# A transformer trunk kernel whose opening is laid out anew, with the Toeplitz transfers issued half by ScalarE and half by GpSimd

## The chip, the cores and the metric

The kernel runs on one core of a Trainium2 chip as one launch. The metric is the device time of one execution in microseconds (us). The kernel before took 1409.36 us, the median of three runs (1405.4 to 1412.83).

## The reference, cut to what matters

The program computes a trunk of two layers on 512 tokens of 1024 channels. Each layer has a mixer and a squared-ReLU MLP, each behind an RMSNorm that is modulated by adaLN values. The change touches layer 0's first sub-layer alone:

```
m = (c @ ada_w + ada_b);  shift, scale, gate = split(m, 3)        # 1024 x 3072 weights per sub-layer
h = rmsnorm(x, norm_g) * (1 + scale) + shift
proj = h @ ab_w_in;  ua, ub = proj[:, :512], proj[:, 512:]
ya = pool_mixer(ua)   # four groups: mean over the last 2, 4, 8, 16 tokens, minus ua, then @ pool_w[g], * pool_scale
yb = s5_mixer(ub)     # 32 groups of 16 channels, 64 complex states each, then gelu and a sigmoid gate (glu_w)
x = x + (1 + gate) * (concat(ya, yb) @ ab_w_out)
```

Layer 1 (attention), both MLPs and the last norm are computed by code that the diff leaves as it is.

## The kernel before, in words

**Engines and order.** Each of the five engines has its own program, written by hand in the order in which it runs. They meet at semaphores. An engine takes its instructions in order, so whatever stands behind a waiting instruction waits too. The names of the engine blocks are `sp` (SyncE, issues most transfers), `pool` (GpSimd), `act` (ScalarE), `dve` (VectorE) and `pe` (TensorE).

**Products.** Activations lie transposed, channels on partitions, and 512 tokens are the columns. A float32 product is made of three products of the faster fp32r type (`product`, L1508): high x high, high x low, low x high. Weights come in slots of 1024 x 256 numbers (1 MB). `load(n)` fetches a slot into one of two raw buffers and waits for `lo_ready`. `prep(n)` is done twice: ScalarE makes the high part (L704), VectorE the low part (L1151). A slot gives two tiles of 24 products each. Slots 0 to 3 are `ab_w_in`, slot `GLU` is `glu_w`, then come four slots `AB_OUT` and the MLP.

**adaLN values.** `ada_w` of a sub-layer comes in 32 blocks of 128 x 768 (384 KB), eight for a "unit", a quarter of the values. Layer 0 has units 0 to 7, which are blocks 0 to 63. Before, the first 24 blocks (`ADA_EARLY`) land in a ring `ada_first` of 10 places, the others in a ring `ada_ring` of 3. TensorE works off blocks 0 to 7 (`ada_early`: six float32 products of one column each, twelve matmul instructions). VectorE works off all others, one `ada_step` (L981, L984) for each block, and TensorE sums each unit over partitions (`ada_sums`).

**State-space mixer.** Its sequence is cut into runs of 8 steps, 64 runs. From the parameters VectorE makes powers of the transition (`pw_re`, `pw_im`) and the products `f_re`, `f_im`; GpSimd makes `g_re`, `g_ni`. TensorE transposes `f` to `e_re`, `e_im` (eight groups, `mats_ps` 1 to 8), and multiplies `bd` by `g` to get the kernels `kr` (`mats_ps` 9 to 12). ScalarE copies these out of PSUM (`mats_out`). Sixteen transfers (L484), issued by `sp`, spread `kr` into the banded matrices `toep`. Slots 0 and 1 give `ub`, which goes to DRAM and comes back by runs (`u_scratch`, `u_run`, L770). TensorE then makes the `injections`, VectorE scans them in two halves (`chain`), TensorE adds `toep` x `u_run` and the two halves of `state_outputs`, and the result goes through DRAM (`y_scratch`), through gelu, the GLU products and the sigmoid gate into the second half of `cat`, the input of `AB_OUT`.

**Pooling mixer.** GpSimd makes the sliding means of `ua` (slots 2 and 3) by shifted additions (L602 to L611). TensorE multiplies them by `pool_w`.

**Order of TensorE before.** Parameter transposes; transposes of `c_nat`; blocks 0 to 3; transposes of x with ones-products of the squares (`x_squares`); blocks 4 to 7; `f` transposes; `kr` products; slots 0, 1, 2; injections; slot 3; `toep`; `state_outputs` half 0; sums of unit 3; half 1; sums of unit 4; pooling products; GLU; `AB_OUT`; norm; MLP.

Of the kernel before, what the change touches and what calls it, by code (L numbers as in the profile page):

```python
# [21 lines left out]
P = 128  # L22
D = 1024
# [18 lines left out]
PAD = 16  # L42

# [10 lines left out]
ADA_FIRST = 10  # L54


def trunk(nc, x, c, norm_g, ada_w, ada_b, mlp_w1, mlp_w2, ab_w_in, ab_w_out, pool_w, pool_scale,
# [51 lines left out]
    ada_first = place("ada_first", [P, ADA_FIRST, ADA_Q], F32, offset=w_at)  # L109
    at = [h_at]  # L110
    x_nat = lay(at, "x_nat", [P, NB, D])
    g_tmp = lay(at, "g_tmp", [P, GT, RUN + 1, C])
# [7 lines left out]

    at = [arena]
# [3 lines left out]
    at[0] += 512  # L125
    g_re = lay(at, "g_re", [P, GT, RUN + 1, C])
    g_ni = lay(at, "g_ni", [P, GT, RUN + 1, C])
    toep = lay(at, "toep", [P, G, P])
    e_at = at[0]
# [8 lines left out]

    at = [f_at]
    ub = lay(at, "ub", [P, 4, RUN, NRUN])  # L140
    kr = place("kr", [2 * C, GT, P], F32, offset=at[0])
    ua = lay(at, "ua", [P, 4, L + PAD])
    at = [f_at]

    y_run = place("y_run", [P, G, NRUN], F32, offset=f_at)
    y_act = place("y_act", [P, 4, L], F32, offset=f_at)
# [6 lines left out]
    sq_x = place("sq_x", [P, 4, L], F32, offset=e_at + 8192)  # L153
# [8 lines left out]
    at = [u_at]  # L162
    pw_re = lay(at, "pw_re", [P, GT, RUN + 1])
    pw_im = lay(at, "pw_im", [P, GT, RUN + 1])
    pw_ni = lay(at, "pw_ni", [P, GT, RUN + 1])
    cb = [lay(at, f"cb{i}", [P, GT, C]) for i in range(2)]
    bb = [lay(at, f"bb{i}", [P, GT, C]) for i in range(2)]
    assert at[0] <= u_at + 8192

    at = [u_at + 8192]  # L170
    bz = [lay(at, f"bz{i}", [P, GT, C]) for i in range(2)]
    bd = [lay(at, f"bd{i}", [P, GT, 2 * C]) for i in range(2)]
    skip = lay(at, "skip", [2 * C, GT])
# [126 lines left out]
    norm_part = sem("norm_part")  # L300
# [43 lines left out]
    toep_in = sem("toep_in")  # L344
    u_out = sem("u_out")
# [4 lines left out]
    x_squared = sem("x_squared")  # L350
    sq_ready = sem("sq_ready")
    u_in = sem("u_in")
    ua_pad = sem("ua_pad")
    pooled = sem("pooled")
# [75 lines left out]
    def _(sp):  # L430
# [6 lines left out]
        sp.dma_start(raw_b[0:8, :], rows(final_g)).then_inc(small_in, 16)  # L437
        sp.dma_start(raw_b[8:12, :], rows(pool_scale[0])).then_inc(small_in, 16)
        sp.dma_start(raw_b[12:16, :], rows(glu_b[0])).then_inc(small_in, 16)
# [32 lines left out]
        more_ada(2)  # L472
        sp.dma_start(x_nat[:, :, :], x[0].rearrange("(t p) d -> p t d", p=P)).then_inc(x_in, 16)
        more_ada(12)
        load(0, slots[0])
        more_ada(ADA_EARLY - 14)
        load(1, slots[1])
        load(2, slots[2])

        sp.wait_ge(kr_ready, 1)  # L480
        sp.wait_ge(toep_zero, 1)
        for m in range(RUN):
            for g2 in range(2):
                sp.dma_start(  # L484
                    toep[m * C:(m + 1) * C, :, :].rearrange("c (t g) n -> c g t n", g=2)[
                        :, g2, :, (RUN - 1 - m) * C:],
                    kr[g2 * C:(g2 + 1) * C, :, 0:(m + 1) * C]).then_inc(toep_in, 16)
        load(3, slots[3])
        more_ada(ADA_RING)
        more_ada(8 - ADA_RING)  # L490
        load(GLU, slots[GLU])
        load(AB_OUT, slots[AB_OUT])
        more_ada(16)
        load(AB_OUT + 1, slots[AB_OUT + 1])
        more_ada(4)
# [38 lines left out]
    def _(pool):  # L534
# [14 lines left out]
        pool.tensor_copy(recip[:, :], small[:, 0:PAD].bitcast(I32)).then_inc(consts, 1)  # L549
        pool.memset(toep[:, :, :], 0.0).then_inc(toep_zero, 1)  # L550

# [15 lines left out]

        pool.wait_ge(powers, 1)
        pool.wait_ge(c_ready, 1)

        def bc(c_t):
            return c_t[:, :, :].unsqueeze(2).to_broadcast([P, GT, RUN + 1, C])

        def bp(p_t):
            return p_t[:, :, :].unsqueeze(3).to_broadcast([P, GT, RUN + 1, C])

        def tt(o, a, b, op):
            own(pool.tensor_tensor(o, a, b, op))
            settle()

        tt(g_re[:, :, :, :], bc(cb[0]), bp(pw_re), ALU.mult)
        tt(g_tmp[:, :, :, :], bc(cb[1]), bp(pw_ni), ALU.mult)
        tt(g_re[:, :, :, :], g_re[:, :, :, :], g_tmp[:, :, :, :], ALU.add)
        tt(g_ni[:, :, :, :], bc(cb[0]), bp(pw_ni), ALU.mult)
        tt(g_tmp[:, :, :, :], bc(cb[1]), bp(pw_re), ALU.mult)
        pool.tensor_tensor(g_ni[:, :, :, :], g_ni[:, :, :, :], g_tmp[:, :, :, :], ALU.subtract)\
            .then_inc(g_ready, 1)

        for w in (0, 1):
            pool.wait_ge(h_ready, 8)  # L590
            own(pool.memset(work[w][:, 0:PAD], 0.0))
        pool.wait_ge(ua_pad, 1)
        for ct in range(4):
            pool.wait_ge(act_drain, drains[first_tile[AB_IN + 2] + ct][1])
            if ct:
                pool.wait_ge(pooled, ct)
            u = ua[:, ct, :]
            src, step = u, 1
            for r in range(ct + 1):
                settle()  # L600
                dst = work[r % 2][:, :]
                own(pool.tensor_tensor(dst[:, PAD:], src[:, PAD:], src[:, PAD - step:PAD + L - step],  # L602
                                       ALU.add))
                src, step = dst, 2 * step
            win = WINDOWS[ct]
            settle()
            own(pool.tensor_tensor(src[:, PAD:PAD + win], src[:, PAD:PAD + win], recip[:, 0:win],
                                   ALU.mult))
            own(pool.tensor_scalar(src[:, PAD + win:], src[:, PAD + win:], 1.0 / win, None, ALU.mult))
            settle()  # L610
            pool.tensor_tensor(u[:, PAD:], src[:, PAD:], u[:, PAD:], ALU.subtract).then_inc(pooled, 1)  # L611
# [56 lines left out]
    def _(act):  # L668
# [16 lines left out]
        for ri, src in enumerate((ssm_c_re, ssm_c_im)):  # L685
            for twice in range(2):
                act.dma_start(c_nat[ri][:, :, twice, :],
                              src[0].rearrange("(b g) c p -> (g c) b p", b=4)).then_inc(cn_in, 16)
        for ri, src in enumerate((ssm_b_re, ssm_b_im)):
            act.dma_start(bb[ri][:, :, :], src[0].rearrange("(t g) p c -> (g p) t c", g=2)).then_inc(b_in, 16)  # L690
        act.dma_start(skip[:, :], ssm_d[0].rearrange("(t q) -> q t", q=2 * C),
                      allow_slow_non_contiguous=True).then_inc(d_in, 16)
        act.dma_start(pool_w_t[:, :, :], pool_w[0].rearrange("g c d -> c g d")).then_inc(poolw_in, 16)

        def prep(n, q=None):
            m, over = n, 0
            if q is not None:
                over = q
# [247 lines left out]
    def _(dve):  # L946
# [991 lines left out]
```

## Time and profile before

| | before |
|---|---|
| median of 3 runs | 1409.36 us |
| the profiled execution | 1407.79 us |
| its span, first to last instruction | 1406.0 us |
| TensorE busy | 1301.4 us, 93% |
| VectorE busy | 813.8 us, 58% |
| ScalarE busy | 458.8 us, 33% |
| GpSimd busy | 157.7 us, 11% |
| mean granted TensorE clock | 0.954 of full speed |

The profile records one execution. Its time outside the span is 1.8 us. A busy TensorE is not at its peak: its granted clock has two levels, and the same instruction takes longer at the lower one. So the granted clock (PEclk, 1.00 is 2.4 GHz and 0.50 is 1.2 GHz) is read beside each stretch.

### The profile page before, as it was taken

Reading aid. Unit: us, or ns where it says so; the run is one execution under the profiler, and the core shown is the slowest. Engines: PE = TensorE matmul, PEld = TensorE weight load, DVE = VectorE, ACT = ScalarE, POOL = GpSimd, SP = SyncE. Lnnn points to the kernel's source line nnn. Section 1 sums busy time; section 2 is a strip of 40 time slices with the busy share of each in tenths; the row PEclk is TensorE's granted clock in tenths of the full one; section 3 lists DMA queues with packets and bytes.
Section 4 is the critical chain, followed back from the end, with each engine's and each line's share of the span. In section 5 each row is a group of like instructions: output and inputs, shape, how many; then the busy total and the mean of one; then the engine's idle time right before and its main releaser. Section 6 shows DMA issues by size and latency. Waiting matters only on the chain.

```text
span 1406.0 us, 16180 instructions
## 1 busy us (share of the span) xinstructions
PE 1301.4 (93%) x6140; PEld 1046.0 (74%) x6140; DVE 813.8 (58%) x1132; ACT 458.8 (33%) x605; POOL 157.7 (11%) x172
## 2 busy tenths in 40 slices
PE   4549788899999999999999998999999999999999
PEld 4347686788888888888778895555778888888887
DVE  2989787766555465565446895765364343343432
ACT  1223213233132141221343226777143132241321
POOL 1700440310000000015000000111310000000022
PEclk9768858999999999999999998999999999999999
DMA  8235745735544444442212230000213332223321
GB/s 255 69 97 157 180 131 180 253 120 180 165 163 170 160 157 157 157 157 76 91 60 90 90 101 19 0 1 0 82 53 106 98 105 96 89 89 93 101 74 60
DMA packets 136912, 157.68 MB, mean 112 GB/s; under 512 B 24168, under 2 KB 117536, under 8 KB 136864
## 3 DMA queue, kind: packets, MB, share of 16 engines
q1 hardware_dynamic: 121808, 151.72, 33.2%
q10 hardware_dynamic: 14480, 3.74, 1.4%
q0 software_dynamic: 576, 1.57, 0.3%
q8 instruction: 30, 0.49, 0.1%
q14 instruction: 18, 0.15, 0.0%
HBM read 151.65 MB, written 4.19 MB: 111 GB/s over the span
## 4 chain that ended last, share of the span: by engine, by line
PE 77%; DVE 12%; DMA 4%; ACT 3%; ACTq 2%; issue 1%; POOL 0%; DVEq 0%; SPq 0%
PE psum L1502 76%; DMA ada_ring<-in_ada_w 3%; DVE w_lo L1151 1%; DVE ada_acc L984 1%; ACTq L690 1%; DVE work L1168 1%; DVE bz L955 1%; PE psum L1506 1%; DVE h_lo L1180 1%; DVE work L955 1%; ACT w_hi L704 1%; ACT z_sb L895 1%; DVE s_t L955 1%; DMA u_scratch<-ub 0%; DVE bd L1125 0%
## 5 line engine op out<-in xcount | busy, mean ns | idle before, releaser
L1502 PE MATMUL psum<-h_hi,w_hi 128*128 128x512 f32 x880 | 346.7, 394 | 16.1 <-DVE w_lo L1151 8.0
L1502 PE MATMUL psum<-h_lo,w_hi 128*128 128x512 f32 x880 | 344.2, 391 | 0.0
L1502 PE MATMUL psum<-h_hi,w_lo 128*128 128x512 f32 x880 | 344.0, 391 | 0.0
L704 ACT ACTIVATE w_hi<-w_raw 128x2048 fp32r<-128x2048 f32 x92 | 174.8, 1900 | 354.6 <-PE psum L1502 316.9
L1151 DVE TENSOR_TENSOR w_lo<-w_raw,w_hi 128x2048 fp32r<-128x2048 f32 x92 | 213.8, 2324 | 108.7 <-ACT w_hi L704 108.3
L1502 PEld LDWEIGHTS psum<-h_hi,w_hi 128*128 128x128 f32 x880 | 165.5, 188 | 56.8 <-issue 13.8
L1502 PE MATMUL psum<-a_hi,w_hi 128*128 128x512 f32 x512 | 202.4, 395 | 0.0
L1502 PE MATMUL psum<-a_hi,w_lo 128*128 128x512 f32 x512 | 202.2, 395 | 0.0
L1502 PE MATMUL psum<-a_lo,w_hi 128*128 128x512 f32 x512 | 202.1, 395 | 0.0
L1502 PEld LDWEIGHTS psum<-h_hi,w_lo 128*128 128x128 f32 x880 | 165.4, 188 | 35.9
L1502 PEld LDWEIGHTS psum<-h_lo,w_hi 128*128 128x128 f32 x880 | 165.6, 188 | 34.8
L1299 DVE SCALAR_TENSOR_TENSOR xT<-psum,mods,xT 128x512 f32<-128x512 f32 x80 | 59.2, 749 | 193.3 <-PE psum L1502 193.2
L1344 DVE TENSOR_TENSOR work<-work 128x512 f32<-128x512 f32 x64 | 44.2, 691 | 127.4 <-ACT work L837 126.6
L1502 PEld LDWEIGHTS psum<-a_hi,w_lo 128*128 128x128 f32 x512 | 96.3, 188 | 23.0
L1502 PEld LDWEIGHTS psum<-a_hi,w_hi 128*128 128x128 f32 x512 | 96.3, 188 | 22.7
L1502 PEld LDWEIGHTS psum<-a_lo,w_hi 128*128 128x128 f32 x512 | 96.3, 188 | 22.7
L837 ACT ACTIVATE work<-psum 128x512 f32<-128x512 f32 x64 | 38.2, 598 | 212.3 <-PE psum L1502 212.3
L559 POOL TENSOR_TENSOR sumsq<-xT 128x512 f32<-128x512 f32 x4 | 4.2, 1042 | 724.7 <-DVE xT L1299 724.7
L1334 DVE SCALAR_TENSOR_TENSOR ada_acc<-ada_l_ring,pb,ada_acc 128x768 f32<-128x768 f32 x56 | 60.0, 1072 | 1.1
L1348 DVE TENSOR_TENSOR a_lo<-work,a_hi 128x512 fp32r<-128x512 f32 x64 | 44.3, 693 | 2.5
L563 POOL TENSOR_TENSOR sumsq<-sumsq,work 128x512 f32<-128x512 f32 x24 | 43.5, 1814 | 1.9
L984 DVE SCALAR_TENSOR_TENSOR ada_acc<-ada_ring,pb,ada_acc 128x768 f32<-128x768 f32 x28 | 32.6, 1165 | 18.6 <-DMA ada_ring<-in_ada_w 17.2
(281 smaller groups left out, 1503.6 us busy)
## 6 DMA issues: line engine op xcount, KB each, us to landing
w_raw<-in_mlp_w SPq DMA_DIRECT2D x64, 1024.0 KB, 5.4
ada_l_ring<-in_ada_w SPq DMA_DIRECT2D x64, 384.0 KB, 6.3
ada_ring<-in_ada_w SPq DMA_DIRECT2D x40, 384.0 KB, 4.6
w_raw<-in_cd_w_in SPq DMA_DIRECT2D x14, 1024.0 KB, 5.2
ada_first<-in_ada_w SPq DMA_DIRECT2D x24, 384.0 KB, 3.7
w_raw<-in_ab_w_in SPq DMA_DIRECT2D x4, 1024.0 KB, 7.0
w_raw<-in_ab_w_out SPq DMA_DIRECT2D x4, 1024.0 KB, 7.2
w_raw<-in_cd_w_out SPq DMA_DIRECT2D x4, 1024.0 KB, 5.1
```

Of the source, the lines that this page charges most:

```text
L563: ins = pool.tensor_tensor(sumsq[:, :], sumsq[:, :], work[3][:, 0:L], ALU.add)
L690: act.dma_start(bb[ri][:, :, :], src[0].rearrange("(t g) p c -> (g p) t c", g=2)).then_inc(b_in, 16)
L704: act.activation(w_hi[n % 2][:, :, 0:w], raw[n % 2][:, :, 0:w], ACT.Copy).then_inc(hi_ready, 1)
L837: act.activation(work[t % 2][:, 0:L], bank[(t0 + t) % 4], ACT.Relu)\
L955: own(dve.tensor_tensor(o, a, b, op))
L984: ins = dve.scalar_tensor_tensor(out=acc[:, :], in0=buf[:, at_, :], scalar=pb[:, k:k + 1], in1=acc[:, :], op0=ALU.mult, op1=ALU.add)
L1151: dve.tensor_tensor(w_lo[n % 2][:, :, 0:w], raw[n % 2][:, :, 0:w], w_hi[n % 2][:, :, 0:w].bitcast(F32), SB).then_inc(lo_ready, 1)
L1299: dve.scalar_tensor_tensor(out=xT[:, k, :], in0=bank[t % 4], scalar=mods[:, a, 16 + k:17 + k], in1=xT[:, k, :], op0=M, op1=A).then_inc(dve ...
L1334: ins = dve.scalar_tensor_tensor(out=ada_acc[:, :], in0=src, scalar=pb[:, k:k + 1], in1=ada_acc[:, :], op0=M, op1=A)
L1344: dve.tensor_tensor(work[2][:, 0:L], work[t % 2][:, 0:L], work[t % 2][:, 0:L], M)\
L1348: dve.tensor_tensor(a_lo[:, t, :], work[2][:, 0:L], a_hi[:, t, :].bitcast(F32), SB)\
L1502: return nc.tensor.matmul(o, lhsT, rhs, start=start, stop=stop, **kw)
```

## The change: what it does

1. `sp` no longer issues the three small parameter loads, and x comes before the adaLN blocks. `ada_first` gets 11 places, at an address where it no longer covers the weight slots' high and low parts. ScalarE loads `ssm_b` in its natural layout (two transfers with 8 KB rows) in place of the scattered layout. Its transfers of `c_nat`, `pool_w` and `ssm_d` are moved behind the copies of x.
2. TensorE transposes `ssm_b` (32 small transposes into bank 6), where before none was needed.
3. TensorE works off blocks 0 to 39, that is units 0 to 4. Units 0 to 2 come in one stretch in the opening, unit 3 ahead of the `toep` products and unit 4 between the two halves of `state_outputs` (`ada_unit`). VectorE keeps blocks 40 to 63.
4. The squares of x are summed by ScalarE (`accum_out`), and VectorE spreads the result, so that the ones-products go.
5. The transposes of `f` and the `kr` products move behind slots 0 and 1, and behind the pooling mixer. TensorE's order from the first slot on is: slots 0, 1; `f` transposes; slots 2, 3; injections; `ua` x `pool_w`; products with band matrices that do the sliding mean; `kr` products; unit 3; `toep`; half 0; unit 4; half 1; GLU.
6. GpSimd builds the band matrices after the first norm, in place of the `g` products and the shifted additions. VectorE makes the `g` products, after the rotations.
7. The blocks from 24 on are loaded when all `kr` are out (`mats_out` 12). The 16 `toep` transfers are issued after that too, eight by ScalarE and eight by GpSimd.

```diff
-ADA_FIRST = 10
+ADA_FIRST = 11
...
-    ADA_PE = 8
+    ADA_PE = 8 * 5
...
+    def toep_part(m, g2):
+        return toep[m * C:(m + 1) * C, :, :].rearrange("c (t g) n -> c g t n", g=2)[:, g2, :, (RUN - 1 - m) * C:]
...
-        sp.wait_ge(kr_ready, 1)
-        sp.wait_ge(toep_zero, 1)
-        for m in range(RUN):
-            for g2 in range(2):
-                sp.dma_start(
...
+        for n in range(2, AB_OUT + 1):
+            load(n, slots[n])
+
+        sp.wait_ge(mats_out, 12)
+        more_ada(22)
         load(AB_OUT + 1, slots[AB_OUT + 1])
-        more_ada(4)
+        more_ada(6)
...
# GpSimd
+        pool.wait_ge(h_ready, 8)
+        pool.wait_ge(recip_ready, 1)
+        for g in range(4):
+            win = WINDOWS[g]
+            own(pool.memset(band(g), 1.0 / win))
...
+        pool.wait_ge(u_out, 16 * 4)
         pool.memset(toep[:, :, :], 0.0).then_inc(toep_zero, 1)
+        pool.wait_ge(toep_zero, 1)
+        pool.wait_ge(mats_out, 12)
+        for m in range(RUN):
+            pool.dma_start(toep_part(m, 1), kr[C:2 * C, :, 0:(m + 1) * C]).then_inc(toep_in_pool, 16)
...
-        tt(g_re[:, :, :, :], bc(cb[0]), bp(pw_re), ALU.mult)
...
# ScalarE
         for k in range(KC):
             act.wait_ge(xT_ps, k + 1)
...
+            act.activation(xT[:, k, :], bank[k % 4], ACT.Copy).then_inc(xT_out, 1)
+        x_sums = small[:, 52:56]
+        for b in range(NB):
+            own(act.activation(sq_x[:, :], x_nat[:, b, :], ACT.Square, accum_out=x_sums[:, b:b + 1]))
...
         prep(0)
+        prep(1)
+        act.wait_ge(params_ps, 2)
...
+        settle()
+        act.sem_inc(c_ready, 1)
         modulate(0)
...
+            prep(n + 2)
+        for i in range(8):
+            act.wait_ge(mats_ps, i + 1)
...
+        u_by_runs()
...
+        act.wait_ge(mats_out, 12)
+        act.wait_ge(toep_zero, 1)
+        for m in range(RUN):
+            act.dma_start(toep_part(m, 0), kr[0:C, :, 0:(m + 1) * C]).then_inc(toep_in, 16)
...
# VectorE
+        dve.wait_ge(c_ready, 1)
         modulate(0)
...
+        prep(GLU)
+        ada_steps(6)
         ada_collect(3)
+        ada_collect(4)
         ada_gate(0, 4)
-        ada_steps(8)
...
# TensorE
+        def ada_unit(u):
+
+            for e in range(8 * u, 8 * u + 8):
+                at_ = e - ADA_EARLY
+                pe.wait_ge(ada_in[at_ % ADA_RING], 16 * (at_ // ADA_RING + 1))
+                for j in range(6):
+                    o = bank[4][:, (u - 3) * 6 + j:(u - 3) * 6 + j + 1]
+                    last = mm(o, ada_ring[:, at_ % ADA_RING, j * P:(j + 1) * P], pb[:, e % 8:e % 8 + 1],
...
+        for e in range(ADA_EARLY):
+            if e == ADA_EARLY - 4:
+                spread(0)
             ada_early(e)
...
+        plain_slots(AB_IN, 2, h_ready, 0)
+        pe.wait_ge(c_ready, 1)
         pe.wait_ge(f_ready, 1)
         for i in range(8):
...
-        plain_slots(AB_IN, 3, h_ready, 0)
-        injections()
-        plain_slots(AB_IN + 3, 1, h_ready, 0)
...
+        pe.wait_ge(inj_read, 1)
+        ada_unit(3)
+        pe.wait_ge(toep_in, 16 * RUN)
+        pe.wait_ge(toep_in_pool, 16 * RUN)
...
             if half == 0:
-                pe.wait_ge(inj_read, 2)
-                ada_sums(8 * 4, 3)
-        ada_sums(8 * 5, 4)
...
+                ada_unit(4)
```

## Rows read from the trace of the kernel before

**Rows 1.** The chain that ended last, in order of time: start, us, what.
```profile
48.85 5.18 DVE bz L955
...
83.98 2.30 DVE f_im L1143
```
**Rows 2.** Timeline of TensorE, opening: start, us, instructions merged, idle before.
```profile
21.65 10.23 PE L1502 MATMUL psum<-pb,ada_first 128*128 128x1 f32 x48
31.75 3.65 PE L1506 MATMUL psum<-ident,x_nat 128*128 128x128 f32 x16
...
50.04 7.47 PE L1502 MATMUL psum<-pb,ada_first 128*128 128x1 f32 x48
86.33 3.77 PE L1506 MATMUL psum<-ident,f_re 128*128 128x128 f32 x16 [28.82 <-DVE f_im L1143]
...
93.95 0.41 PE L1502 MATMUL psum<-g_re,bd 128*32 128x128 f32 x2
...
100.74 0.38 PE L1502 MATMUL psum<-g_ni,bd 128*32 128x128 f32 x2
```
**Rows 3.** Windows, TensorE on ada_first alone: us, busy (x), PEclk, DMA share, GB/s.
```profile
52.00:53.00 1.00, 1.00 (x11) 1.00 0.62 86
...
55.00:56.00 1.00, 1.00 (x6) 0.50 0.77 289
```
**Rows 4.** Windows, all of TensorE, with the same columns.
```profile
90.00:91.00 1.00, 1.00 (x7) 0.69 0.86 288
...
150.00:151.00 1.00, 1.00 (x25) 0.50 0.00 0
...
170.00:185.00 15.00, 14.30 (x68) 0.50 0.10 39
...
195.00:203.00 8.00, 7.15 (x64) 0.50 0.84 268
```
**Rows 5.** Timeline of TensorE, from the first slot to AB_OUT.
```profile
108.35 0.77 PE L1502 MATMUL psum<-h_hi,w_hi 128*128 128x512 f32 x1 [5.79 <-DVE h_lo L1180]
...
170.70 13.89 PE L1502 MATMUL psum<-u_run,toep 128*128 128x64 f32 x64 [5.04 <-ACT ua L762]
...
201.59 0.69 PE L1502 MATMUL psum<-s_t,g_ni 64*128 64x63 f32 x4
...
220.95 0.76 PE L1502 MATMUL psum<-yg_hi,w_hi 128*128 128x512 f32 x1 [3.95 <-DVE yg_lo L1277]
...
236.25 0.48 PE L1502 MATMUL psum<-h_hi,w_hi 128*128 128x512 f32 x1
```
**Rows 6.** Timeline of VectorE.
```profile
39.89 0.43 DVE L955 TENSOR_TENSOR bz<-bb,sm 128x256 f32<-128x256 f32 x1
...
218.06 2.14 DVE L984 SCALAR_TENSOR_TENSOR ada_acc_b<-ada_ring,pb,ada_acc_b 128x768 f32<-128x768 f32 x2 [2.30 <-DMA ada_ring<-in_ada_w]
...
236.15 4.20 DVE L1287 TENSOR_TENSOR cat_f<-gate_t,y_act 128x512 f32<-128x512 f32 x4
```
**Rows 7.** Timeline of ScalarE.
```profile
88.33 0.60 ACT L750 ACTIVATE e_re<-psum 128x512 f32<-128x512 f32 x1 [0.26 <-PE psum L1506]
...
133.32 0.60 ACT L762 ACTIVATE ub<-psum 128x512 f32<-128x512 f32 x1 [4.84 <-PE psum L1502]
...
144.76 1.91 ACT L704 ACTIVATE w_hi<-w_raw 128x2048 fp32r<-128x2048 f32 x1 [10.84 <-PE psum L1502]
...
207.29 0.63 ACT L806 ACTIVATE yg_hi<-y_act 128x512 fp32r<-128x512 f32 x1
...
217.79 0.63 ACT L806 ACTIVATE yg_hi<-y_act 128x512 fp32r<-128x512 f32 x1
```
**Rows 8.** DMA issues, 0 to 340 us: tensors, queue, count, KB each, median us to landing.
```profile
ada_ring<-in_ada_w SPq DMA_DIRECT2D x40, 384.0 KB, 4.6
...
x_nat<-in_x SPq DMA_DIRECT2D x1, 2048.0 KB, 10.7
...
toep<-kr SPq DMA_DIRECT2D x2, 128.0 KB, 5.0
```
**Rows 9.** Timelines of SyncE and of GpSimd: issues of transfers.
```profile
117.83 11.43 SPq L484 DMA_DIRECT2D toep<-kr x16
...
203.64 2.26 POOL L616 DMA_DIRECT2D y_scratch<-y_run  x4 [4.50 <-ACT y_run L794]
```

More of the change, by code:

```diff
@@ L42 @@
 PAD = 16
+BAND = P + PAD
 H, HD = 8, 64
@@ L1267, in _ @@
             chain(half)
+        prep(GLU)
+        ada_steps(6)
         ada_collect(3)
+        ada_collect(4)
         ada_gate(0, 4)
-        ada_steps(8)
-        prep(GLU)
-        ada_steps(4)
-        ada_collect(4)
-        ada_steps(2)
+        for g in range(4):
+            dve.wait_ge(cat_hi, g + 1)
+            dve.tensor_tensor(h_lo[:, g, :], pool_f[:, g, :], h_hi[:, g, :].bitcast(F32), SB).then_inc(cat_ready, 1)
         for ct in range(4):
@@ L1278, in _ @@
                .then_inc(gelu_lo, 1)
-        for g in range(4):
-            dve.wait_ge(cat_hi, g + 1)
-            dve.scalar_tensor_tensor(out=h_lo[:, g, :], in0=bank[4 + g], scalar=pb[:, 16 + g:17 + g],
-                                     in1=h_hi[:, g, :].bitcast(F32), op0=M, op1=SB).then_inc(cat_ready, 1)
         prep(AB_OUT)
@@ L1677, in injections @@
             last.then_inc(inj_ps, 1)
-        plain_slots(AB_IN, 3, h_ready, 0)
+        plain_slots(AB_IN, 2, h_ready, 0)
+        pe.wait_ge(c_ready, 1)
+        pe.wait_ge(f_ready, 1)
+        for i in range(8):
+            if i >= 2:
+                pe.wait_ge(mats_out, i - 1)
+            f = (f_re, f_im)[i // 4]
+            for r in range(4):
+                t = (i % 4) * 4 + r
+                last = transpose(bank[4 + i % 2][:, r * P:(r + 1) * P],
+                                 f[:, t, :, :].rearrange("p m c -> p (m c)"))
+            last.then_inc(mats_ps, 1)
@@ L1680, in _ @@
+        for n in (AB_IN + 2, AB_IN + 3):
+            slot_ready(n)
+            for r in range(2):
+                tile(n, first_tile[n] + r, r)
+        pe.wait_ge(mats_out, 8)
         injections()
-        plain_slots(AB_IN + 3, 1, h_ready, 0)
-        pe.wait_ge(toep_in, 16 * 2 * RUN)
+        pe.wait_ge(poolw_in, 16)
         pe.wait_ge(act_drain, drains[first_tile[GLU] - 1][1])
+        for b in range(NB):
+            for g in range(4):
+                last = mm(bank[b][:, g * P:(g + 1) * P], ua[:, g, b * P:(b + 1) * P], pool_w_t[:, g, :],
+                          g == 0, g == 3, skip_group_check=True)
+            last.then_inc(v_ps, 1)
@@ new lines, in _ @@
+        pe.wait_ge(bands, 1)
+        pe.wait_ge(v_copied, NB)
+        for g in range(4):
+            d_cols = slice(g * P, (g + 1) * P)
+            mm(bank[g][:, 0:PAD], v_tok[:, 0, d_cols], first_band(g), True, False, skip_group_check=True)
+            mm(bank[g][:, PAD:BAND], v_tok[:, 0, d_cols], band(g)[:, PAD:], False, False, skip_group_check=True)
+            for b in range(1, NB):
+                w = min(BAND, L - b * P)
+                last = mm(bank[g][:, b * P:b * P + w], v_tok[:, b, d_cols], band(g)[:, 0:w], False, b == NB - 1,
+                          skip_group_check=True)
+            last.then_inc(pool_ps, 1)
```

410 lines of the change are left out of this document (183 added, 227 removed).

## The prediction, as put on record before the change was run

> **What bounds the kernel now.** I read the page's busy shares first. TensorE is busy for 93% of the span, so the change can only win or lose where TensorE is idle or slow. That is the opening, up to layer 0's MLP, and the diff touches nothing else. So I read the chain that ended last over the first 300 us. There it runs through VectorE. One of the six small `bz` products took 5.18 us, where the first of them took 0.43 [rows 1, 6], since GpSimd was making the `g` products at the same time. The chain then waits until `f_im` is done at 86.3, with TensorE idle for 28.8 us before it [rows 1, 2]. The first slot product starts at 108.35 and `toep` at 170.70. The last `state_outputs` end at 202.28 (201.59 + 0.69). The GLU starts at 220.95 and AB_OUT at 236.25 [rows 5].
>
> The third view decides the case: TensorE's granted clock, beside the spacing of its instructions. The products of the adaLN blocks load 128 x 128 weights for a single column. The first 48 took 10.23 us, 0.213 us each. The next 48 began while the clock stood at 1.00 and took 7.47 us. In them the clock fell to 0.50 although TensorE was busy without a gap: eleven products a microsecond before the fall, six after it [rows 2, 3]. With 0.213 for the later ones, about 27 ran in the first 3.0 us, 0.11 each. The page records 1.00 for the first 48 as well, but their spacing is that of the low level. `toep` and `state_outputs` ran at 0.50 throughout, busy all the time [rows 4]. So TensorE is slow at just the work that this change gives to it.
>
> **The change part by part.** TensorE's path is the sum, since it takes 32 more blocks in order.
>
> *Opening.* x is issued at about 2 us and, with its 10.7 us to landing [rows 8], is there at 12.7. The 32 transposes of `ssm_b` stand ahead. The trace has none of their shape. Their bounds are nothing and the 0.228 us of an x transpose (3.65 / 16 [rows 2]), 7.3 us in all, from about 8 us, when the two loads may have landed (estimate). So x transposes start between 12.7 and 15.5. I take 15. There are 32. At 0.228 they are 7.3 us. The clock rose 4.3 us into the `f` transposes (0.69 in the microsecond from 90 [rows 2, 4]). If it does so here, 19 take 4.3 and 13 take 2.0, between half the spacing and all of it: 21.3. Then 288 products: 27 in 3.0 us and 261 x 0.213 = 55.6, ending at 79.9. Four spreading products (eight instructions, 1.7), eight transposes of `c_nat` (1.8), ScalarE's four small copies (1.8, 0.45 each as an estimate, below its 0.60 for 512 columns [rows 7]) and three operations of about 0.6 to 0.8 us for the first `h` (2.4) give 87.6. The first slot product starts at **88**, 20 us earlier. If the clock doesn't rise at x it is 92; if the `ssm_b` transposes are free, 86.
>
> What is taken off the path costs nothing now: VectorE's chain loses GpSimd's contention and some 16 blocks and has `f` ready near 45 us (estimate), with TensorE's blocks to hide it until 80. Without that cover `f` would bound the opening at about 45.
>
> *To the last `kr`.* Slots 0 and 1 take 25.0 us (108.35 to 133.32 [rows 5, 7]), some 3 of it lost to the low clock at their start. ScalarE's copy, issue and `prep(3)` take 2.9 (0.60, 0.4, 1.91). The eight copies go with the `f` transposes at 0.86 each (0.60 + 0.26 [rows 7]), less the last: 6.3. Slots 2 and 3 take 22.0, the 25.0 without the slow start. The 128 injection instructions run 25 a microsecond at the low clock [rows 4], so 5.1 us at most and 2.6 at least: 4. The `pool_w` products are 16 x 0.22 = 3.5 (32 pairs span 93.95 to 101.1 [rows 2]), the token copies 2.4, 20 band products, at most 144 columns wide, 4.7, the last pooled copy 0.7. The `kr` products take 7.0 and 16 small ones 2 (nothing to 3.5), the last copy 0.6. The sum is 81, so `kr` is out at **169**. VectorE hides its `g` products under slots 2 and 3. It is done about 10 us before TensorE asks; if GpSimd's bands hold it up longer, the rest comes on top one for one.
>
> *The moved transfers.* All 16 now come after `kr`. On SyncE they took 11.43 us, 0.71 each. GpSimd issued four others in 2.26 [rows 9]. Eight on each queue are 4.5 to 5.7 us, and the largest lands 5.0 later [rows 8], at 180. Behind ScalarE's eight stand the high parts of `cat` and the first y copies, neither due before 208. GpSimd has nothing due. What hides the transfers is unit 3: without it they would cost about 11 us. So who issues them is worth nothing.
>
> *Units and states.* Block 24 is loaded only after `mats_out` 12. It lands 4.6 us later [rows 8]: 173.6. A unit is 96 products x 0.213 = 20.4 us. The ring of three keeps up, barely: (4.6 + 0.4 + 2.56) / 3 = 2.5 a block against 2.56. Unit 3 ends at 194.0, `toep` (13.9 [rows 5]) at 207.9, half 0 (7.1 [rows 4]) at 215.0, unit 4 at 235.4, half 1 at **242.5**. That is 40.2 later than the 202.3 of before.
>
> *Given back.* Before, the GLU waited until 18.7 us after the states, because VectorE stood in adaLN steps and their loads [rows 5, 6]. The first gelu was ready 5.6 after the states and the last 16.1 [rows 7]. Now VectorE's six blocks after unit 4 end about 5 us after the states (estimate from the 4.6), the `h_lo` of the pool at 8. The GLU starts at 8.7, does its first 24 products by 17, the others by 22.5, and AB_OUT starts at 24 instead of 34.0. But its fifth step needs `cat_f`, behind a `prep` and six more blocks: 28, plus 4.2 [rows 6], plus 0.7 is 32.9, where before the step came at 39.5 (34.0 + 5.5). So 6.6 us come back.
>
> **Sum:** 40.2 - 6.6 = +33.6. The profiled execution took 1407.8, so 1441.4. The median shown is 1.6 above it. I predict **1442 us**, slower by 2.3%.
>
> **The rivals.**
>
> *The clock stays up (other side).* If TensorE keeps 2.4 GHz through the one-column products, 288 x 0.113 = 32.5 in place of 58.6, and 2 less beside them, bring the first slot product to 60. The units become bound by their ring, (4.6 + 0.4 + 1.4) / 3 = 2.1 a block, 8.8 less for both. `toep` and the states are half as long, 14 less. In all 51 less: **1392**, faster by 1.2%. It beats the old kernel once some 34 of those 51 us come true. For it speaks the 1.00 recorded early; against it the spacing there and the fall at 53 us [rows 2, 3]. The Trainium skill, TensorE: Matmul & The Clock Gate, Part 1, gives an idle engine 1.2 GHz and a busy one 2.4 GHz; taken as it stands, that speaks for this rival, while the busy stretches at 0.50 here contradict it.
>
> *Only the opening runs at the full clock:* 28 less, about **1414**, no change that can be told.
>
> *The ring doesn't keep up.* The small packets of `toep` and three weight loads share the DMA engines. At 7 us to landing a block takes 3.3 us, 12 more for two units: **1454**. The first blocks of unit 3 meet the `toep` transfers, which speaks for a part of it.
>
> *The transfers on GpSimd come late.* They decide from 25 us after `kr`, about 3 us for each issue against 0.57. At 4 us each: **1449**.
>
> **How the numbers follow.** Chances: my forecast 0.69, clock up 0.12, opening alone 0.05, ring 0.10, GpSimd late 0.04. A measurement of this kernel tells about 0.5% from no change, 7 us. The first rival is the faster case, with 0.01 for a mix; the second is most of the same. The forecast's own terms leave 1430 to 1452. The range for 8 in 10 goes to the second rival below and past the ring above: 1413 to 1457.
>
> **What would show it.** The first slot product at 86 to 92, products of `ada_first` 0.21 apart at clock 0.50; `kr` copies ending near 169; two stretches of some 20 us of one-column products on `ada_ring` before `toep` and between the halves; `toep_in` complete long before `toep` begins; the states ending at about 242. The prediction is wrong if one-column products run 0.11 apart for long, or if TensorE waits elsewhere between slot 0 and `kr`.

## The result, and the profile after

The changed kernel took 1451.1 us, the median of four runs (1447.1 to 1452.7). The kernel before took 1408.0 beside it (1405.4 to 1412.8). The ratio is 1.030, with a 95% interval of 1.026 to 1.033. It is slower by 43 us, where 34 were forecast. The direction and the range held. The time lies 9 us above the number.

The page of the changed kernel first: busy shares, the granted clock in 40 slices (36 us each), and the chain that ended last by engine.

```profile
PE 1382.3 (95%) x6596; PEld 1130.7 (78%) x6596; DVE 764.5 (53%) x1109; ACT 463.4 (32%) x615; POOL 118.2 (8%) x186
...
PEclk8579855899999999999999999999999999999999
...
PE 87%; DVE 5%; DMA 3%; ACT 3%; issue 1%; ACTq 0%; POOL 0%; SPq 0%; DVEq 0%
```

TensorE is busier than before, 95% of a longer span, and VectorE less busy. In the chain TensorE's share rose from 77% to 87%, and VectorE's fell from 12% to 5%. The clock line shows where the time went: the low digits all stand in the first 300 us.

TensorE's timeline of the opening (start, us, what, times, in brackets the idle time before it and who ended it). It answers to [rows 2] and the first of [rows 5]:

```profile
10.96 0.47 PE L1501 MATMUL psum<-ident,raw_a 128*128 128x128 f32 x1 [8.30 <-DMA raw_b<-in_glu_b]
...
13.66 3.71 PE L1501 MATMUL psum<-ident,raw_bn 16*128 16x16 f32 x32 [1.74 <-DMA raw_bn<-in_ssm_b_im]
17.30 5.91 PE L1501 MATMUL psum<-ident,x_nat 128*128 128x128 f32 x32
23.05 49.18 PE L1497 MATMUL psum<-pb,ada_first 128*128 128x1 f32 x240
...
73.94 10.24 PE L1497 MATMUL psum<-pb,ada_first 128*128 128x1 f32 x48
84.32 1.94 PE L1501 MATMUL psum<-ident,c_nat 128*128 128x128 f32 x8
90.46 0.77 PE L1497 MATMUL psum<-h_hi,w_hi 128*128 128x512 f32 x1 [4.20 <-DVE h_lo L1166]
```

The 28.8 us of waiting for `f_im` are gone: VectorE has `f` ready at 45.1. The opening now has 288 one-column products, which take 59.4 us, where 96 stood before (10.23 + 7.47 us). Here as in the prediction a "product" of this kind is one matmul instruction: a float32 product is made of two. The windows of that stretch and of the later ones (busy time and instructions of each engine, the granted clock, DMA share, GB/s), beside [rows 3, 4]:

```profile
24.00:25.00 1.00, 1.00 (x11) 1.00 (x11) 0.86 (x5) 0.98 (x2) 0.00 (x0) 1.00 0.08 16
...
26.00:27.00 1.00, 1.00 (x6) 1.00 (x6) 0.93 (x3) 0.97 (x3) 0.00 (x0) 0.50 0.76 301
30.00:70.00 40.00, 40.00 (x189) 40.00 (x189) 14.71 (x11) 3.95 (x3) 0.00 (x0) 0.50 0.61 180
174.00:203.00 29.00, 21.41 (x99) 21.30 (x100) 0.00 (x0) 2.19 (x4) 4.65 (x8) 0.52 0.76 176
203.00:216.00 13.00, 13.00 (x63) 13.00 (x62) 0.00 (x0) 0.00 (x0) 0.00 (x0) 0.50 0.11 32
```

Eleven instructions a microsecond become six, within 2 us of the first window, and TensorE is busy all the time. It is the same fall as in [rows 3], and it lasts for all 40 us of the long window. `toep` (203 to 216) runs at 0.50 too, behind unit 3.

The later landmarks on TensorE's timeline:

```profile
177.22 7.81 PE L1497 MATMUL psum<-pb,ada_ring 128*128 128x1 f32 x36 [4.17 <-DMA ada_ring<-in_ada_w]
189.10 12.96 PE L1497 MATMUL psum<-pb,ada_ring 128*128 128x1 f32 x60 [4.07 <-DMA ada_ring<-in_ada_w]
202.36 13.88 PE L1497 MATMUL psum<-u_run,toep 128*128 128x64 f32 x64 [0.30 <-PE psum L1497]
...
223.25 20.64 PE L1497 MATMUL psum<-pb,ada_ring 128*128 128x1 f32 x96
...
258.29 0.76 PE L1497 MATMUL psum<-yg_hi,w_hi 128*128 128x512 f32 x1 [7.13 <-DVE yg_lo L1276]
...
283.31 0.50 PE L1497 MATMUL psum<-h_hi,w_hi 128*128 128x512 f32 x1 [3.34 <-DVE h_lo L1287]
```

`toep` starts right behind unit 3 (0.30 us idle): its transfers are hidden. Unit 3 itself waited for its blocks a second time, 4.07 us, which the forecast had only as a rival. VectorE stood idle from 173.5 to 241.8. The transfers, by issuing engine (KB, us from issue to landing), of the Toeplitz ones the two largest:

```profile
ada_ring<-in_ada_w SPq DMA_DIRECT2D x10, 384.0 KB, 3.9
toep<-kr POOLq DMA_DIRECT2D x1, 128.0 KB, 8.7
toep<-kr ACTq DMA_DIRECT2D x1, 128.0 KB, 10.2
```

ScalarE issued its eight in 7.90 us from 173.70, GpSimd in 4.65 from 174.40. The last landed at 189.8, 12.6 us before `toep` began.

### The profile page after: what moved, and what is told of

Its sections match the earlier page's. It is cut to its first block, busy times and chain, and to the rows that moved or that the text cites. A ratio compares the mean times of both kernels' runs of the same rounds, so it can differ in the third digit from the quotient of the medians.

```text
span 1449.9 us, 17018 instructions
## 1 busy us (share of the span) xinstructions
PE 1382.3 (95%) x6596; PEld 1130.7 (78%) x6596; DVE 764.5 (53%) x1109; ACT 463.4 (32%) x615; POOL 118.2 (8%) x186
## 4 chain that ended last, share of the span: by engine, by line
PE 87%; DVE 5%; DMA 3%; ACT 3%; issue 1%; ACTq 0%; POOL 0%; SPq 0%; DVEq 0%
PE psum L1497 85%; DMA ada_ring<-in_ada_w 2%; PE psum L1501 2%; DVE w_lo L1149 1%; DVE work L1156 1%; DVE h_lo L1166 1%; DVE ada_acc L982 1%; DMA raw_bn<-in_ssm_b_im 1%; ACT z_sb L893 1%; ACT w_hi L686 1%; DMA y_scratch<-y_run 0%; DVE cat_f L1282 0%; ACT h_hi L727 0%; DMA y_t<-y_scratch 0%; DVE xT L1294 0%
## 5 line engine op out<-in xcount | busy, mean ns | idle before, releaser
L1497 PEld LDWEIGHTS psum<-pb,ada_first 128*128 128x128 f32 x288 | 59.6, 323 | 0.0
L1497 PE MATMUL psum<-pb,ada_first 128*128 128x1 f32 x288 | 59.4, 344 | 0.0
L1497 PE MATMUL psum<-pb,ada_ring 128*128 128x1 f32 x192 | 41.4, 352 | 8.2 <-DMA ada_ring<-in_ada_w 8.2
```

Of the source, the lines that this page charges most:

```text
L1497: return nc.tensor.matmul(o, lhsT, rhs, start=start, stop=stop, **kw)
```

## The experiments

Two theories stood after the first look. The **clock theory**: the loss is in the one-column products. They stand on TensorE's path, they run 0.21 us apart at the low clock where 0.11 would do, and they leave the clock low for `toep` and the states. The **transfer theory**: the Toeplitz transfers, moved behind `kr` and split over two queues, cost the time, by their issue or by holding up unit 3's blocks. Each ratio below is to the kernel before, timed on the same chip, with its 95% interval. Each edit is made to the changed kernel.

**1. All sixteen transfers by ScalarE.**

```diff
-        for m in range(RUN):
-            pool.dma_start(toep_part(m, 1), ...).then_inc(toep_in_pool, 16)
...
             act.dma_start(toep_part(m, 0), kr[0:C, :, 0:(m + 1) * C]).then_inc(toep_in, 16)
+            act.dma_start(toep_part(m, 1), kr[C:2 * C, :, 0:(m + 1) * C]).then_inc(toep_in_pool, 16)
```

> All 16 Toeplitz transfers are issued by ScalarE, none by GpSimd. My theory: whoever issues them, unit 3's one-column products hide them. In the changed kernel the eight ScalarE issues ended at 181.6 us; sixteen end at about 190, the last lands near 196, and toep starts at 202.4 only because unit 3 ends there. So 1451 us, within 3 us. Rival: the issue on two queues is part of the result; then toep waits, and with sixteen issues of 1 us and 10 us to landing it starts at 205 or later, 1454 or more.

Measured: 1450.8 us, ratio 1.030 (1.028 to 1.033). The last transfer landed at 190.2, and `toep` again starts 0.30 us behind unit 3, at 199.1. Who issues the transfers is worth nothing here.

**2. The transfers wait until 27 blocks are done** (three of unit 3).

```diff
+        pool.wait_ge(ada_used_pe, 27)
...
+        act.wait_ge(ada_used_pe, 27)
```

> The Toeplitz transfers wait until TensorE has used block 26, so that the reload of the ring doesn't meet them. My theory: the 4.1 us that TensorE waited at 185 us for the reload, which took 9.1 us to land, come from sharing the DMA engines with the Toeplitz transfers. The wait shrinks to under 1 us, unit 3 ends near 198.5, toep starts at 199 to 200: 1448 us. Rival: the reload is slow for another reason, or the later transfers now hold up toep themselves: 1451 us or more.

Measured: 1452.8 us, ratio 1.031 (1.028 to 1.034). The timeline of unit 3:

```profile
174.42 18.05 PE L1499 MATMUL psum<-pb,ada_ring 128*128 128x1 f32 x84 [3.96 <-DMA ada_ring<-in_ada_w]
195.78 2.72 PE L1499 MATMUL psum<-pb,ada_ring 128*128 128x1 f32 x12 [3.31 <-DMA ada_ring<-in_ada_w]
```

Without the transfers beside them seven blocks run without a gap. The wait didn't go: it moved behind the seventh, with the transfers. So the blocks and the transfers do contend, for about 3 to 4 us, but the order gains next to nothing: from the last `kr` to `toep` 27.7 us pass, where it was 28.7 in the changed kernel and 28.3 in run 1. The expected 3 us were a miss.

**3. Units 3 and 4 with a wide operand.** The block's column of the condition is broadcast to 128 columns, so each product is 128 columns wide, and VectorE reads every 128th column back. Each product computes 128 columns in place of one, and the values stay the same. (The edit also makes unit 3 wait until VectorE has read the injections of both halves.)

```diff
-                    last = mm(o, ada_ring[...], pb[:, e % 8:e % 8 + 1], ...)
+                    last = mm(bank[b_][:, c_:c_ + 128], ada_ring[...],
+                              pb[:, e % 8:e % 8 + 1].to_broadcast([P, 128]), ...)
```

> Units 3 and 4 multiply by the same column repeated 128 times in place of one column, with the same weight loads, blocks and transfers; VectorE reads one of the 128 results. My theory: the low clock belongs to the one-column form. With 128 columns the clock rises some 4 us into each unit, a product then takes 0.11 instead of 0.21 us, and the loads become the bound: unit 4 takes 15 instead of 20.7 us, unit 3 ends 4 us earlier, 1441 us. Rival: the clock is withheld in this stage whatever the form, or the extra columns cost their own time: units as long as now or longer, 1451 us or more.

Measured: 1434.8 us, ratio 1.020 (1.018 to 1.022). Timeline and windows:

```profile
185.79 5.88 PE L1501 MATMUL psum<-pb,ada_ring 128*128 128x128 f32 x36 [4.50 <-DMA ada_ring<-in_ada_w]
...
195.75 7.33 PE L1501 MATMUL psum<-u_run,toep 128*128 128x64 f32 x64 [0.30 <-PE psum L1501]
```
```profile
178.00:182.00 4.00, 2.98 (x20) 2.59 (x19) 0.00 (x0) 1.92 (x4) 0.00 (x0) 0.89 1.11 145
182.00:184.00 2.00, 0.00 (x0) 0.00 (x0) 0.00 (x0) 0.27 (x1) 0.00 (x0) 1.00 1.08 243
...
196.00:203.00 7.00, 7.00 (x64) 6.94 (x63) 0.00 (x0) 0.00 (x0) 0.00 (x0) 1.00 0.25 73
```

The granted clock, 0.50 when unit 3 begins (174 to 178 us), rises within it and is 1.00 from 182 to 184. Here the wide products run faster than the narrow ones did. `toep`, which the edit leaves alone, takes 7.3 us in place of 13.9, and each half of the states 3.8 in place of 7.1. That was more than expected: 16 us instead of 10. Unit 3 is still bound by its ring (21.3 us for 8 blocks).

**4. Units 3 and 4 by VectorE**, as before the change (`ADA_PE = 8 * 3`, with 22 `ada_step`s in place of six behind the `prep` of the GLU).

> Units 3 and 4 are worked off by VectorE, as in the kernel before, and TensorE only sums them; all else stays. My theory: the two units cost TensorE 49 us of its path (28.7 from the last kr to toep and 20.7 between the halves) while VectorE stands idle from 173.5 to 241.8. TensorE then waits for toep to land near 186, ends the states at about 218 instead of 251, and VectorE's 22 blocks give some of it back: 1418 to 1424 us. Rival: the blocks are bound by their loads on either engine and the GLU waits for VectorE: 1440 us or more.

Measured: 1430.1 us, ratio 1.016 (1.013 to 1.018).

```profile
190.88 13.91 PE L1499 MATMUL psum<-u_run,toep 128*128 128x64 f32 x64 [17.68 <-DMA toep<-kr]
```

With unit 3 gone nothing hides the transfers, and they cost 17.7 us of waiting where I had 11. The GLU then waited 12.7 us for its input. So 21 us come back, not 27 to 33.

**5. All five units wide**, the three of the opening too.

```diff
-                last = mm(o, ada_first[...], pb[:, e % 8:e % 8 + 1], ...)
+                last = mm(psum[:, at_ * P:(at_ + 1) * P], ada_first[...],
+                          pb[:, e % 8:e % 8 + 1].to_broadcast([P, P]), ...)
```

> All five units that TensorE takes, the three of the opening too, are done with the block's column of the condition broadcast to 128 columns, so that each product is 128 wide; the results are read back from every 128th column. The clock theory (one-column products pull the granted clock down, 128-wide ones keep it at 1.00): the 288 products before slot 0 are 0.11 us apart instead of 0.20 to 0.21 (48 in 10.24 us and 240 in 49.18 in the changed kernel), so 32 us instead of 59, and the first slot product starts at 62 to 66 us instead of 90.5. All that follows moves up with it, so 25 to 28 us come off the kernel with only units 3 and 4 wide (1434.8): 1407 to 1410 us, no change from the kernel before. The rival (the opening is then bound by the landing of the blocks, or by f, which VectorE has ready at 45 us, or by the load queue): the first slot product comes no earlier than 75, and the time is 1420 or more.

Measured: 1408.3 us, ratio 1.0005 (0.999 to 1.002).

```profile
24.87 27.07 PE L1504 MATMUL psum<-pb,ada_first 128*128 128x128 f32 x240 [0.74 <-ACT xT L700]
...
63.77 0.47 PE L1504 MATMUL psum<-h_hi,w_hi 128*128 128x512 f32 x1 [4.37 <-DVE h_lo L1173]
```
```profile
30.00:40.00 10.00, 10.00 (x92) 10.00 (x91) 8.83 (x9) 0.99 (x2) 0.00 (x0) 1.00 1.05 332
40.00:50.00 10.00, 10.00 (x92) 10.00 (x92) 5.89 (x3) 1.91 (x1) 0.00 (x0) 1.00 1.05 391
```

The 240 products take 27.1 us in place of 49.2 and the first slot product comes at 63.8 in place of 90.5. The time is the one that was expected. The 43 us of the change's loss are made good by this one edit.

They are not all the adaLN products' own. At the end of the states this run is 48.2 us ahead of the changed kernel: 26.7 by the opening, 3.2 and 5.1 by units 3 and 4, and 13.2 by `toep` and the states. Those last ran at the low clock in the kernel before as well (13.9 us for `toep`), so a part of the gain makes up for the 41 us that units 3 and 4 and their loads still take of TensorE's path (25.5 and 15.6). Run 8 takes them off it.

**6. Only the opening wide**, units 3 and 4 at one column.

> Only the three units of the opening are 128 wide; units 3 and 4 stay at one column, the other half of the run in which all five were wide (1408.3) and the complement of the one in which only units 3 and 4 were (1434.8). If the two halves add up: first slot product at 64 us, 1451.1 - 26.5 = 1424 to 1426 us, toep at the low clock in 13.8. If the low clock of the opening carried over and slowed unit 3 or kr as well: less than 1420.

Measured: 1428.9 us, ratio 1.015 (1.012 to 1.018). The first slot product comes at 62.7 and `toep` at 174.3, 28 us before its start in the changed kernel. At the MLP 28.1 us are still there (312.97 against 341.08), at the end 22.2. The other 5 us are lost in layer 1's attention, which no edit touches. A stretch of it, first in this kernel, then at the same distance from the MLP in the changed one:

```profile
913.00:1013.00 100.00, 94.19 (x372) 55.12 (x371) 60.32 (x120) 70.78 (x138) 13.86 (x48) 0.97 0.01 2
```
```profile
941.10:1041.10 100.00, 94.20 (x388) 56.73 (x387) 58.71 (x119) 70.61 (x138) 13.38 (x47) 1.00 0.03 11
```

TensorE's waits are the same there (4.5 us for `probs_b` the longest in both), but the granted clock is 0.97 in place of 1.00, and 372 matmul instructions run where 388 did. So the two halves of run 5 don't add up exactly (16.3 + 22.2 = 38.5 against 42.8). Why the clock dips in one kernel and not in the other is open.

**7. Units 3 and 4 with 32 columns** (the edit of run 3, 32 for 128).

> Only units 3 and 4 are widened, to 32 columns instead of 128 (that one: 1434.8 us, toep 7.3 us at clock 1.00; one column: 1451.1, toep 13.8 at 0.50). If any width beyond one column keeps the clock up: 1433 to 1437, toep in 7 to 8 us. If the clock goes by how much of the time the array has columns streaming: the clock falls as with one column, toep takes 13 to 14 us, the units stay at 0.20 to 0.21 a product, and the time is 1449 to 1453.

Measured: 1453.1 us, ratio 1.033 (1.030 to 1.036).

```profile
186.60 13.01 PE L1501 MATMUL psum<-pb,ada_ring 128*128 128x32 f32 x60 [4.33 <-DMA ada_ring<-in_ada_w]
199.91 13.89 PE L1501 MATMUL psum<-u_run,toep 128*128 128x64 f32 x64 [0.30 <-PE psum L1501]
```
```profile
190.00:199.00 9.00, 9.00 (x45) 9.00 (x44) 0.00 (x0) 0.00 (x0) 0.00 (x0) 0.50 0.56 149
200.00:213.00 13.00, 13.00 (x62) 13.00 (x62) 0.00 (x0) 0.00 (x0) 0.00 (x0) 0.50 0.12 32
```

At 32 columns the products take 0.217 us each (13.01 / 60), and `toep` stays at the low level. So the broadcast operand alone doesn't help. Here and in run 3 the clock is at 0.50 when unit 3 begins, with about the same waits in it (4.3 and 4.5 us): with 128 columns it rises, with 32 it never does. I draw no rule from these widths.

**8. Unit 3 by VectorE in the opening, unit 4 by VectorE behind the GLU's `prep`**, units 0 to 2 wide. Nothing of adaLN is left between `kr` and the states.

```diff
+    ADA_IN = 8 * 4
...
+        ada_steps(8)
         ada_collect_early()
...
-        ada_unit(3)
...
-                ada_unit(4)
...
-        ada_steps(6)
+        ada_steps(14)
```

> Units 0 to 2 on TensorE, 128 wide, as in the run before this one. Unit 3's blocks are loaded in the opening and done by VectorE behind f (eight blocks on VectorE while TensorE does slots 0 and 1), unit 4 and layer 1's first blocks by VectorE after the prep of the GLU; nothing of adaLN stands on TensorE between kr and the states. Theory (the change loses by units 3 and 4 lying on TensorE's path and by the slow opening, and by nothing else): first slot product at 62 to 66, kr out some 80 later at 145, toep waits for its transfers with nothing to hide them (17.7 us when unit 3 was on VectorE) and starts at 163, toep and the two halves at the low clock after that wait 28, so the states end near 191 to 195, 7 to 11 before the 202.3 of before; the GLU then waits for VectorE at most what it waited before (18.7). Time 1385 to 1400 us. The rival (VectorE's fourteen blocks after the prep only move the wait to the GLU, as with units 3 and 4 on VectorE, where the GLU waited 12.7 us for its input): the states end early but the GLU starts no earlier than 215, and the time is 1400 to 1410.

Measured: 1398.4 us, ratio 0.991 (0.989 to 0.994). It beats both kernels. `kr` was out at 152 and not 145. Unit 3's blocks had landed only at 54.8, VectorE did them ahead of the first `h`, and the first slot product came at 68.8 after 9.1 us of idle time, at the low clock. `toep` waited for its transfers and ran at the low clock:

```profile
170.32 13.91 PE L1503 MATMUL psum<-u_run,toep 128*128 128x64 f32 x64 [18.66 <-DMA toep<-kr]
```

**9. The same with 56 idle products in that wait** (128 columns, two instructions each, results unread).

> As the run before this one, with 56 products of 128 columns whose results nobody reads put between kr and toep, where TensorE otherwise waits for the transfers. They change no result. The clock theory: toep then runs at 1.00, 7.3 us instead of 13.9, and each half of the states in 3.7 instead of 7.1, so up to 13 us come off the states' end against the run before this one; what reaches the end of the kernel is as much as VectorE lets through to the GLU: 1376 to 1390 us if its input is ready, no change from the run before this one if VectorE is the bound there. The rival (toep and the states take their time from their operands or shapes, not from what ran before them): toep stays near 13.9 us and the time is within 2 us of the run before.

Measured: 1396.9 us, ratio 0.991 (0.989 to 0.993).

```profile
151.65 12.77 PE L1503 MATMUL psum<-ident 128*128 128x128 f32 x112
170.96 13.92 PE L1503 MATMUL psum<-u_run,toep 128*128 128x64 f32 x64 [6.54 <-DMA toep<-kr]
```
```profile
161.00:163.00 2.00, 2.00 (x20) 2.00 (x19) 1.01 (x1) 2.00 (x4) 0.00 (x0) 1.00 1.07 204
167.00:171.00 4.00, 0.04 (x1) 0.04 (x1) 1.88 (x3) 0.00 (x0) 0.00 (x0) 0.71 0.91 231
```

The fill was too short. The clock fell in the 6.5 us behind it, so this run could not tell.

**10. The same with 84.**

> As the run with 56 idle products, with 84. The 56 ended at 164.4, 6.5 us before the Toeplitz transfers had landed, and the granted clock stood at 0.71 on average from 167 to 171 and at 0.50 when toep began, so that run told nothing of the clock in toep. At 0.228 us for an idle product of two passes, 84 last 19.2 us and bridge the wait. The clock theory: toep follows at 1.00 in 7.3 us, each half of the states takes 3.7, the states end near 186 instead of 198.6, the GLU starts at 192 to 194 instead of 205.2, and the time is 1384 to 1388 us. The rival (toep and the states take 13.9 and 7 us after any wait for transfers, whatever TensorE did): no change from 1397.

Measured: 1392.5 us, ratio 0.990 (0.987 to 0.993).

```profile
149.41 19.02 PE L1503 MATMUL psum<-ident 128*128 128x128 f32 x168
168.28 7.26 PE L1503 MATMUL psum<-u_run,toep 128*128 128x64 f32 x64
...
196.99 0.76 PE L1503 MATMUL psum<-yg_hi,w_hi 128*128 128x512 f32 x1 [12.69 <-DVE yg_lo L1282]
```
```profile
168.00:175.00 7.00, 7.00 (x65) 7.00 (x65) 3.63 (x5) 0.00 (x0) 0.00 (x0) 1.00 0.83 237
```

`toep` takes 7.3 us and the states end at 182.9 instead of 198.1 in run 8 and 198.8 in run 9. No adaLN product stands near it: what counts is what TensorE did just before. Of the 15.3 us against run 8 about half, 8.2, are left at the first MLP product (278.8 against 286.9). At the end the medians are 5.9 and 4.4 us below those of runs 8 and 9, and the intervals of the three ratios overlap: the gain is clear at `toep` and at the MLP, not at the end. The GLU waited 12.7 us, and not for VectorE's blocks. ScalarE waited 6.1 us for `y_t` to come back from DRAM.

**11. Unit 4, wide, in that place instead of idle products.**

> Unit 3 by VectorE in the opening as in the two runs before, but unit 4 by TensorE between kr and toep, with its columns broadcast to 128, where it hides the Toeplitz transfers; VectorE has six blocks left after the prep of the GLU instead of fourteen. Theory: kr out at 152 as with unit 4 on VectorE, unit 4 takes 22 us beside the transfers (as unit 3 did when all units were wide), toep starts at 174 at the full clock, 7.3 us, the states 7.5, end at 189; VectorE is ready, the GLU starts near 195 instead of 204.6 and AB_OUT near 208 instead of 218.7: 1386 to 1390 us. The rival (VectorE's six blocks are loaded only behind unit 4's, so the GLU waits for them as it waited 10.8 us when all units were wide): GLU at 203 or later, 1395 or more.

Measured: 1392.2 us, ratio 0.990 (0.986 to 0.993).

```profile
167.06 5.86 PE L1510 MATMUL psum<-pb,ada_ring 128*128 128x128 f32 x36 [5.39 <-DMA ada_ring<-in_ada_w]
...
177.06 7.33 PE L1510 MATMUL psum<-u_run,toep 128*128 128x64 f32 x64 [0.30 <-PE psum L1510]
...
201.71 0.77 PE L1510 MATMUL psum<-yg_hi,w_hi 128*128 128x512 f32 x1 [9.99 <-DVE yg_lo L1289]
```

Useful work hides the transfers as well as idle work does, and no better: the ring waits (5.4 us) put `toep` at 177 instead of 174, and 10 us pass between the states and the GLU, again for the way of y through DRAM.

**12. As run 10, with the adaLN blocks issued only behind the Toeplitz transfers, and 48 idle products.**

> As the run with 84 idle products, but the blocks of unit 4 and the six behind it are issued only when the Toeplitz transfers have landed, and there are 48 idle products for the shorter wait. The question is what makes the exposed transfers take 17 to 19 us after kr instead of the 11 that I worked out. Contention theory (the 384 KB blocks share the DMA engines with the small packets): alone, the 128 KB transfers land within 5 to 6 us of their issue (9.8 and 11.4 beside the blocks), and toep starts 12 to 14 us after the last kr copy. The rest: the states end some 5 us earlier, at 177 to 179; VectorE's fourteen blocks start 10 us later but land faster (1.6 us each), end near 187 with the pool's h_lo, and the y round trip gives the GLU its first input near 190 instead of 197: 1385 to 1390 us. The rival (the transfers are bound by their own small packets): they still take 16 or more, the fill ends too early, toep runs at the low clock, and the time is 1394 or more.

Measured: 1392.8 us, ratio 0.989 (0.986 to 0.991). The two largest transfers, and `toep`:

```profile
toep<-kr ACTq DMA_DIRECT2D x1, 128.0 KB, 7.4
toep<-kr POOLq DMA_DIRECT2D x1, 128.0 KB, 7.0
```
```profile
165.47 13.32 PE L1505 MATMUL psum<-u_run,toep 128*128 128x64 f32 x64 [1.93 <-DMA toep<-kr]
```

Alone, the transfers land 12.2 us after the last `kr` copy (153.3), where they took 16 to 19 beside the blocks; the largest take 7.0 and 7.4 us, not 9.8 and 11.4 as in run 10 (and not the expected 5 to 6). So the 11 us of the forecast were near for transfers without company, and contention makes up the rest. The expected time was missed by 3 us. TensorE was idle for 1.9 us before `toep`, and the clock fell: 0.79 on average from 165 to 167, 0.50 after. `toep` and the states took 27.2 us, where they took 14.6 in run 10, and ended at 192.7, where 177 to 179 were expected. At the first MLP product this run is 7.2 us behind run 10 (286.0 against 278.8). The two medians are equal within the scatter even so (run 12 ranges from 1388.0 to 1394.8): in the two profiles 3 of the 7 us come back in layer 1, which no edit touches. So among runs 10, 11 and 12 the landmarks tell more than the times.

## Why the prediction was right, and where it was too low

**The sum, term by term.** The first slot product was forecast at 88 and came at 90.5. The three terms that made the bulk held: 288 products took 59.4 us (forecast 58.6), the x transposes 5.9 (6.3), and the clock rose before the blocks and fell 2 us into them. (The rise shows in the spacing, 0.21 us from 18 to 22 and 0.11 after it; the recorded clock is 1.00 all the while.) What was short is the start: the two `ssm_b` loads landed at 11.8 and 13.6 and not near 8. Their transposes took 3.7 us (the bounds were 0 and 7.3), and those of x began at 17.3, not 15. How soon the clock falls varies too: in this profile 2.5 us into the blocks, in the profile of run 7, which has the same opening, 5 us. There the first slot product came at 87.7, and in runs 1 to 3 at 87.6 to 88.3. Of these 2.7 us only 1 is left at the MLP (340.0 to 340.4 in runs 1, 2 and 7, against 341.1), so they don't explain the miss.

**To the last `kr`** 83.2 us passed where 81 were summed. The band products took 6.5 (4.7), the `kr` products 11.5 (9). The `kr` products stood in the sum as 7.0 for the 32 large and 2 for the 16 small ones, with 3.5 as the small ones' upper bound. They cost 4.4. `kr` was out at 173.7, forecast 169.

**Unit 3** is the term most mis-sized: from `kr` to `toep` 28.7 us in place of 25.0. The second wait for the ring (4.07 us) was named as a rival ("the first blocks of unit 3 meet the `toep` transfers") and then left out of the sum. Run 2, where the wait moved with the transfers, and run 12 show that it is the contention with them. Unit 4, with no Toeplitz transfers beside it, took 20.6 us and never waited, as forecast (20.4).

**`toep` and the states** held: 13.9, 7.1, 7.1. The states ended at 251.1 where 242.5 were forecast: 2.5 + 2.2 + 3.7 + 0.2, the last for the gaps around the units.

**Given back** held as well: `AB_OUT` began 23.1 us after the states (24), its fifth step 32.2 after (32.9). Behind it 2 us more were lost, a wait of 4.97 us for `w_lo` at 318.8. At the first MLP product the distance to before was 43.7 us, and at the end of the two profiled executions it is 43.9 (43.1 between the medians). In all, 8.6 us more up to the end of the states, 0.7 more given back and 2 lost behind it make the 10 us by which the profiled execution (1451.6) lies above its forecast of 1441.4. No two large errors cancelled, so it is not by luck that the number came out near. The 1.6 us between profile and median are named in the prediction and not added; with them it would be 1443.

**"So who issues them is worth nothing"** held: run 1 came out within 0.4 us.

**The rivals.** The first one, that the clock stays up, was priced at 51 us, for a time of 1392. It did not happen, since one-column products do pull the clock down. As an experiment it did: run 5 keeps the clock up and gains 42.8. At the end of the states it is 48.2 us ahead of the changed kernel (202.9 against 251.1), near the 51. At the GLU it is 44.5, since the GLU then waits 10.8 us for its input in place of 7.1. So the rival had the mechanism's size nearly right and missed what VectorE and the way of y take back. One term of it doesn't follow from its own figures: 2.56 less 2.1 us over 16 blocks is 7.4, not 8.8. Run 5 got 8.3 from the two units.

The second rival, the opening alone at the full clock, was priced at 28 us; run 6 made it and had 28.1 at the MLP and 22.2 at the end. The third, the ring that doesn't keep up, came to a third of its 12 us. The fourth, late transfers on GpSimd, didn't happen: its eight took 0.58 us each. Its limit of 3 us an issue left out the 5.0 us to landing that the sum for the transfers has; with them it is 2.5, and 4 us an issue would give 1454.

The Trainium skill, TensorE: Matmul & The Clock Gate, Part 1, has an idle engine at 1.2 GHz and a busy one at 2.4 GHz. The windows of the opening contradict it for these products: TensorE is busy in each microsecond of 30 to 70 us and the granted clock is 0.50.

## What to carry to other kernels

Read the granted clock beside the spacing of the instructions before moving work to TensorE: a busy TensorE at the low clock costs twice, for its own products and for those right behind them. Where a product needs only one column, try the same product with its operand broadcast to 128: here the clock then stayed at or rose to 1.00, and that was worth 43 us, `toep` and the states included. And when transfers are moved to where other work is said to hide them, ask what that work itself loads at that moment: here the two shared the DMA engines, and each side lost some microseconds.

## What the runs showed that I had not expected

- With a new 128x128 weight load for each product, the width costs nothing here and the clock everything. At 1.00 products of one column start 0.112 us apart (run 7's opening, 24 to 28 us), and so do those of 128 (run 5, 26 to 50 us). At 0.50 those of one, of 32 and of 128 columns all start 0.213 us apart (the changed kernel's opening, run 7's unit 3, the first microseconds of run 3's).
- The effect reaches the next stage: `toep` took 13.9 us behind narrow products and behind a wait, and 7.3 behind wide products or idle ones.
- 1.93 us of idle time ahead of `toep` went with a fall of the clock in the 2 us that follow; `toep` then took 13.3.
- The granted clock of layer 1's attention differs between kernels that have the same code there (0.97 against 1.00 over 100 us), and with it up to 5 us of time. It limits how exactly savings in the opening add up.
- The way of y through DRAM, from the end of the states to the first GLU product, took 6.5 us in run 8, 10.0 in run 11, 11.0 in run 12 and 14.1 in run 10. It bounds the start of the GLU in the best versions (1392 us, 1.0% under the kernel before). Which transfers it meets was not tried.
